# Differential attention on eight cores: the per-group reciprocal root moves from ScalarE to Newton steps on GpSimd

## The chip, the cores and the metric

The kernel runs on all 8 cores of one Trainium2 chip, the same program on each: core n takes sample n and two prompt sequences, 1536 tokens in all. Time is device microseconds of the slowest core. The engines are named as in the profile: PE (TensorE, matmuls; PEld its weight loads), DVE (VectorE), ACT (ScalarE), POOL (GpSimd) and SP (SyncE, which only issues DMAs).

## What is computed

One layer of a diffusion backbone for two request groups. The part that matters here is the differential attention and what follows it, cut from the reference:

```python
def rmsnorm(x, g):
    y = xf * lax.rsqrt(jnp.mean(xf * xf, axis=-1, keepdims=True) + EPS)
    return (y * g.astype(jnp.float32)).astype(x.dtype)
...
        p = jax.nn.softmax(s, axis=-1)
        a = p[:, :, 0] - lam * p[:, :, 1]
        return jnp.einsum('bhqk,bhkd->bhqd', a.astype(v.dtype), v)
...
    o = rmsnorm(o, subg) * (1.0 - lam_init)
    mix = jnp.concatenate([fourier_mix(xf), o], axis=-1) @ w_out
    x = x + gate1 * mix
    h2 = rmsnorm(x, n2) * (1 + scale2) + shift2
    x = x + gate2 * conv_glu(h2, w_gate, w_up, conv_w, conv_b, w_down)
```

EPS is 1e-6. The `rmsnorm` of `o` runs over the 128 values of one head and one query: that is the reciprocal root of this study.

## The kernel before

Every engine has its own program, and semaphores with constant counts order them. The order of the attention's side work is worked out by a planner at build time in units of attention steps and then stands fixed in each engine's instruction stream.

**The attention loop.** There are 156 steps. In a step PE makes the scores of one key tile against 512 queries for both softmax branches (lines 707 and 708), ACT takes the exponential of 128x1024 scores (line 1018), and PE multiplies the exponentials of a step at least two back with the values (line 728, eight matmuls). The scores of step t wait for the exponential of step t-2, so ACT and PE stay within two steps of each other. The steps form 18 groups (head, block of 512 queries): for each head one group of 12 steps (the sample, "s") and one of 2 steps (the prompts, "p"), groups 0 to 11 in turn, so that the ends of an even group and of the odd one behind it lie two steps apart; then 6 more groups of 12 steps, 12 to 17.

**The end of a group.** After the last step of group g (`end_step[g]`, here E), these parts run, each at a place in its engine's order that the planner gives:
- DVE, `evict` and `combine` (E+0.5): copies of the sums out of PSUM (1221, 1223, 1225), reciprocals (1227), the difference of the two branches (1238, four instructions, `w_r`).
- POOL, "sq" (E+2.5): squares of `w_r`, line 1475.
- DVE, `sum_of_squares` (E+5.7): the sum over 128 values (1244), times the squared softmax reciprocal (1247, into `vv`, 128x4).
- ACT, `rstd_of_group` (behind the exponential of step E+8): logarithm (987) and exponential (989) on 128x4, into `rs`.
- DVE, `scaled` (E+9.5): 1252 (128x4), which waits for `rs`, and 1254 (128x512).
- PE, `transposes` (`tr_step[g]`, E+11 or later): four matmuls into bank 7 of PSUM, line 685.
- DVE, `to_mix`: bank 7 to SBUF (1259).

**Bank 7.** One PSUM bank serves all side work of the attention in a fixed order: the transposes, 16 quarters of the modulation matmuls (658, up to group 9), the output projection of the first of three token blocks in 8 rows j (668, three parts each, from step 99 on), and the sum of squares of these 8 rows (677). Each user waits until the one before has been read out: after transposes that is line 1259, after a row j line 1275 on DVE (`residual`).

**The first block's norm.** For each row j, DVE adds the residual (1275), ACT squares it three steps after the row's last part (1010, `square_x1(0, j)`, into `sq2e`), PE sums the eight squares (677), ACT makes the reciprocal root (981, 983) and DVE normalizes (1290, 1293, eight pairs). All of it is under the attention. After the loop PE runs the output projection of the other two blocks (775), DVE and ACT finish their norms, and the gated channel mixer follows.

**Queues.** POOL issues most DMAs itself, in the same order list `pool_order` as the squares: weights of the modulation ("wa", slots of four), the output projection's weights and a reload of x ("wout"), and the first weights of the channel mixer ("gux").

Of the kernel before, what the change touches and what calls it, by code (L numbers as in the profile page):

```python
# [8 lines left out]
BF16 = mybir.dt.bfloat16  # L9
AF = mybir.ActivationFunctionType  # L10
# [14 lines left out]
def build_nc():  # L25
# [31 lines left out]
    with es:  # L57
        def sb(name, shape, dt=F32):
            return es.enter_context(nc.sbuf_tensor(name, list(shape), dt))

        def sem(name):
            return es.enter_context(nc.semaphore(name))
# [94 lines left out]
        tsc = [carve(oS + i * 128 + 112, [128, 4]) for i in range(2)]  # L157
        oS += 256
# [64 lines left out]
        f_ss, f_vv, f_ln, f_rs, f_t = sem("f_ss"), sem("f_vv"), sem("f_ln"), sem("f_rs"), sem("f_t")  # L223
# [119 lines left out]
        while g < NG - 1 or len(op_parts) < 9:  # L343
# [9 lines left out]
            else:  # L353
# [22 lines left out]
        pool_order = sorted([(end_step[g] + 2.5, "sq", g) for g in range(NG)]  # L376
                            + [(ada_step[n - 4] + 0.9, "wa", n) for n in range(4, 16)]
# [490 lines left out]
        def act_program(h):  # L868
# [116 lines left out]
            def rstd_of_group(g):  # L985
                h.wait_ge(f_vv, g + 1)
                h.activation(out=rs[g % 2], in_=vv[g % 2], func=AF.Ln, scale=1.0 / 128, bias=epsc[:]).then_inc(f_ln, 1)
                h.wait_ge(f_ln, g + 1)
                h.activation(out=rs[g % 2], in_=rs[g % 2], func=AF.Exp, scale=-0.5).then_inc(f_rs, 1)

# [9 lines left out]
            def square_x1(i, m):  # L1000
                h.wait_ge(x1_ok, 8 * i + m + 1)
                if i == 0:
                    h.wait_ge(av_mm, u_p + 1)
                    dst = sq2e[m]
                else:
                    n = 8 * (i - 1) + m
                    if n >= 3:
                        h.wait_ge(ss2_mm, 1 + n - 2)
                    dst = sq2[n % 3]
                h.activation(out=dst, in_=x[blocks[i]][:, m, :], func=AF.Square).then_inc(sq2_ok, 1)  # L1010

            for t in range(NA):
                E = E_r[t % NE]
                pr = pairs[t % 2]
                h.wait_ge(qk_mm, t + 1)
                if t >= NE:
                    h.wait_ge(av_mm, t - NE + 1)
                h.activation(out=E.rearrange("p c n -> p (c n)"), in_=ps_all[:, pr[0] * 512: pr[0] * 512 + 1024],  # L1018
                             func=AF.Exp, scale=0.125).then_inc(e_ok, 1)
                for g in range(NG - 1):  # L1020
                    if ln_at[g] == t:
                        rstd_of_group(g)
                for j in range(8):
                    if t == op_parts[j][2] + 3:
                        square_x1(0, j)
                if t == ss_parts[2]:
                    rstd_of_block(0)
# [8 lines left out]
            for m in range(8):  # L1036
                square_x1(1, m)
                if m == 2:
                    rstd_of_group(NG - 1)
# [34 lines left out]
        def dve_program(h):  # L1074
# [166 lines left out]
            def sum_of_squares(g):  # L1241
                s_ = g % 2
                h.wait_ge(f_sq, g + 1)
                h.tensor_reduce(out=ssq[s_], in_=wsq[s_], axis=mybir.AxisListType.X, op=ALU.add).then_inc(f_ss, 1)
                h.wait_ge(f_ss, g + 1)
                h.wait_ge(f_rsq, g + 1)
                h.tensor_tensor(out=vv[s_], in0=ssq[s_], in1=rsq[s_], op=ALU.mult).then_inc(f_vv, 1)

            def scaled(g):
                s_ = g % 2  # L1250
                h.wait_ge(f_rs, g + 1)
# [127 lines left out]
        def pool_program(h):  # L1379
# [82 lines left out]
            for key, what, n in pool_order:  # L1462
# [6 lines left out]
                elif what == "gux":  # L1469
                    h.wait_ge(av_mm, u_p + 1)  # L1470
                    h.dma_start(out=wgx[n], in_=w_gate[n]).then_inc(d_gux[n], 16)
                    h.dma_start(out=wux[n], in_=w_up[n]).then_inc(d_gux[n], 16)
                else:
# [185 lines left out]
```

## Time and profile before

| | |
|---|---|
| median of 3 runs | 765.88 us (764.45 to 766.28) |
| profiled execution, span of its slowest core (core 0) | 765.2 us |
| spans of its other cores | 760.0 to 765.2 us |
| PE busy in that core | 691.3 us (90%) |
| DVE busy | 382.6 us (50%) |
| ACT busy | 357.0 us (47%) |
| POOL busy | 128.5 us (17%) |

The attention lies between about 195 and 384 us of this core. Busy shares over the whole span mix stages with different limits, so the stage is to be read by itself. Matmuls are pipelined and the ends of their records are modelled: a PE instruction's start can be trusted more than its duration.

### The profile page before, as it was taken

Reading aid. Unit: us, or ns where it says so; the run is one execution under the profiler, and the core shown is the slowest. Engines: PE = TensorE matmul, PEld = TensorE weight load, DVE = VectorE, ACT = ScalarE, POOL = GpSimd, SP = SyncE. Lnnn points to the kernel's source line nnn. Section 1 sums busy time; section 2 is a strip of 40 time slices with the busy share of each in tenths; the row PEclk is TensorE's granted clock in tenths of the full one; section 3 lists DMA queues with packets and bytes.
Section 4 is the critical chain, followed back from the end, with each engine's and each line's share of the span. In section 5 each row is a group of like instructions: output and inputs, shape, how many; then the busy total and the mean of one; then the engine's idle time right before and its main releaser. Section 6 shows DMA issues by size and latency. Waiting matters only on the chain.

```text
span 765.2 us, 13221 instructions; the slowest of 8 cores (760.0 to 765.2 us)
## 1 busy us (share of the span) xinstructions
PE 691.3 (90%) x4522; PEld 343.6 (45%) x4522; DVE 382.6 (50%) x682; ACT 357.0 (47%) x466; POOL 128.5 (17%) x178
## 2 busy tenths in 40 slices
PE   1339799999798998999799999999999999999998
PEld 0124354454465665555444444444444444444443
DVE  0342836566357767444676755555555555211111
ACT  2327546556888899888825533333233333000000
POOL 6001225356222213010013001110011000000000
PEclk9859999999989999999999999999999999999999
DMA  8999813812595619600009903322333122311111
GB/s 236 158 203 211 171 44 60 202 48 92 88 157 93 111 27 177 128 3 1 1 2 159 158 1 55 51 38 52 55 56 56 34 43 39 82 66 55 53 59 55
DMA packets 29600, 64.64 MB, mean 84 GB/s; under 512 B 5344, under 2 KB 12896, under 8 KB 28384
## 3 DMA queue, kind: packets, MB, share of 16 engines
q0 software_dynamic: 20640, 50.34, 37.2%
q1 hardware_dynamic: 8896, 13.46, 5.2%
q8 instruction: 39, 0.64, 0.4%
q14 instruction: 25, 0.20, 0.1%
HBM read 93.15 MB, written 9.44 MB: 134 GB/s over the span
## 4 chain that ended last, share of the span: by engine, by line
PE 75%; DVE 9%; DMA 5%; issue 5%; ACT 4%; POOL 1%; DVEq 0%; another core or an unknown queue 0%; ACTq 0%; POOLq 0%
PE ps_all L864 15%; PE ps_all L815 14%; PE ps_all L826 14%; PE ps_all L510 8%; PE ps_all L728 7%; DMA arena<-w_ada 5%; PE ps_all L707 4%; PE ps_all L612 3%; ACT arena L1018 2%; PE ps_all L775 2%; PE ps_all L668 2%; DVE arena L1290 2%; PE ps_all L610 1%; DVE arena L1238 1%; PE ps_all L519 1%
## 5 line engine op out<-in xcount | busy, mean ns | idle before, releaser
L1018 ACT ACTIVATE arena<-ps_all 128x1024 bf16<-128x1024 f32 x156 | 151.2, 1026 | 20.1 <-PE ps_all L708 19.5
L864 PE MATMUL ps_all<-arena 128*128 128x512 bf16 x528 | 114.1, 379 | 0.0
L826 PE MATMUL ps_all<-arena 128*128 128x512 bf16 x504 | 112.4, 379 | 0.8 <-DVE arena L1361 0.8
L815 PE MATMUL ps_all<-arena 128*128 128x512 bf16 x504 | 112.4, 379 | 0.7 <-DVE arena L1303 0.7
L728 PE MATMUL ps_all<-arena 128*128 128x129 bf16 x1248 | 97.3, 223 | 2.7 <-issue 1.4
L728 PEld LDWEIGHTS ps_all<-arena 128*128 128x128 bf16 x1248 | 72.2, 98 | 35.3 <-issue 34.5
L510 PE MATMUL ps_all<-arena 128*128 128x512 bf16 x336 | 82.6, 391 | 5.1 <-DVE arena L1124 3.8
L864 PEld LDWEIGHTS ps_all<-arena 128*128 128x128 bf16 x528 | 51.6, 98 | 62.4 <-issue 0.3
L826 PEld LDWEIGHTS ps_all<-arena 128*128 128x128 bf16 x504 | 49.3, 98 | 60.5 <-issue 1.2
L815 PEld LDWEIGHTS ps_all<-arena 128*128 128x128 bf16 x504 | 49.3, 98 | 60.4 <-issue 1.2
L1071 ACT ACTIVATE arena<-arena 128x1536 f32<-128x1536 f32 (+1 forms) x22 | 31.3, 1424 | 84.4 <-DVE arena L1364 75.6
L707 PE MATMUL ps_all<-arena 64*128 64x512 bf16 (+1 forms) x168 | 60.9, 374 | 6.8 <-ACT arena L1018 5.6
L1375 DVE SCALAR_TENSOR_TENSOR arena<-ps_all,mods,arena 128x512 f32<-128x512 f32 x24 | 18.0, 751 | 93.6 <-PE ps_all L864 93.6
L708 PE MATMUL ps_all<-arena 64*128 64x512 bf16 (+1 forms) x168 | 61.4, 377 | 0.0
L1368 DVE TENSOR_TENSOR arena<-arena,ps_all 128x512 bf16<-128x512 f32 x63 | 39.6, 683 | 37.2 <-ACT arena L1071 37.2
L1357 DVE SCALAR_TENSOR_TENSOR arena<-ps_all,vec,arena 128x1023 f32<-128x1023 f32 x22 | 28.2, 1282 | 58.6 <-ACT arena L1068 55.9
L510 PEld LDWEIGHTS ps_all<-arena 128*128 128x128 bf16 x336 | 33.2, 100 | 46.1 <-issue 11.8
L1063 ACT ACTIVATE arena<-ps_all,vec 128x1024 f32<-128x1024 f32 x22 | 26.5, 1203 | 48.5 <-PE ps_all L815 48.5
L1160 DVE SCALAR_TENSOR_TENSOR arena<-ps_all,vec,arena 128x512 f32<-128x512 f32 (+1 forms) x36 | 26.9, 748 | 29.0 <-ACT arena L934 27.5
L1481 POOL DMA_DIRECT2D arena<-w_gate x19 | 10.4, 547 | 161.8 <-PE ps_all L826 153.4
L925 ACT ACTIVATE arena<-ps_all 128x512 bf16<-128x512 f32 x36 | 21.5, 597 | 33.6 <-PE ps_all L510 33.1
L1475 POOL TENSOR_TENSOR arena<-arena 128x512 f32<-128x512 f32 x18 | 19.0, 1056 | 106.2 <-DVE arena L1238 106.2
(155 smaller groups left out, 802.0 us busy)
## 6 DMA issues: line engine op xcount, KB each, us to landing
arena<-w_ada POOLq DMA_DIRECT2D x24, 512.0 KB, 8.2
arena<-xT POOLq DMA_DIRECT2D x3, 2048.0 KB, 12.3
yT<-arena SPq DMA_DIRECT2D x24, 256.0 KB, 2.1
arena<-w_gate POOLq DMA_DIRECT2D x22, 256.0 KB, 3.9
arena<-w_up POOLq DMA_DIRECT2D x22, 256.0 KB, 4.6
arena<-w_down POOLq DMA_DIRECT2D x8, 704.0 KB, 7.9
arena<-xT POOLq DMA_DIRECT2D x8, 512.0 KB, 34.6
arena<-w_in POOLq DMA_DIRECT2D x3, 1024.0 KB, 36.9
```

Source lines behind the costliest of these rows:

```text
L510: ins = h.matmul(bank(pj_banks[u % 4]), win_slots[g][:, k, mc * 128:(mc + 1) * 128], hT[:, k, b * 512:(b + 1) * 512], start=(k == 0), stop ...
L707: h.matmul(bank(pr[0], n, c0), kt[0:64, :], q[0:64, :], start=True, stop=True)
L708: ins = h.matmul(bank(pr[1], n, c0), kt[64:128, :], q[64:128, :], start=True, stop=True)
L728: ins = h.matmul(o_region(r), E[:, r // 4, qb * 128:(qb + 1) * 128], v_tile(g, ti, qb), start=first and r % 3 == 0, stop=last, skip_group_ ...
L815: ins = h.matmul(bank(ffn_bank(f, b)), wg(f)[:, k, :], hT[:, k, b * 512:(b + 1) * 512], start=(k == 0), stop=(k == 7))
L826: ins = h.matmul(bank(ffn_bank(f, 3 + b)), wu(f)[:, k, :], hT[:, k, b * 512:(b + 1) * 512], start=(k == 0), stop=(k == 7))
L864: ins = h.matmul(bank(down_bank(j)), wd[d_][:, f, :], uT[:, f, b * 512:(b + 1) * 512], start=(f == 0), stop=(f == NFC - 1))
L1018: h.activation(out=E.rearrange("p c n -> p (c n)"), in_=ps_all[:, pr[0] * 512: pr[0] * 512 + 1024], func=AF.Exp, scale=0.125).then_inc(e_o ...
L1071: h.activation(out=t1[:, 0:cols], in_=t1[:, 0:cols], func=AF.Silu).then_inc(si_ok, 1)
L1160: h.scalar_tensor_tensor(out=dst, in0=src_, scalar=gcol, in1=ln_r[v % 2], op0=ALU.mult, op1=ALU.mult).then_inc(qn_ok, 1)
L1357: h.scalar_tensor_tensor(out=t1[:, 1:1024], in0=gs[:, 0:1023], scalar=w0, in1=t1[:, 1:1024], op0=ALU.mult, op1=ALU.add).then_inc(cv_ok, 1)
L1368: h.tensor_tensor(out=uT[:, f, b * 512:(b + 1) * 512], in0=t1[:, b * 512:(b + 1) * 512], in1=bank(ffn_bank(f, 3 + b)), op=ALU.mult).then_i ...
```

## The change

The logarithm and the exponential on ACT per group are gone. DVE's `sum_of_squares` gets two more instructions of 128x4 behind line 1247 (which now also divides by 128): one adds EPS, one makes a first guess of the reciprocal root from the bits of the number read as an integer. Each waits for the one before. Then POOL refines the guess by three Newton steps of four instructions each, 12 instructions of 128x4, each waiting on the semaphore of the one before. The block stands in POOL's order at E+6.4. `scaled` on DVE stays at E+9.5 and now waits for the twelfth. The squares of the first block's rows move from ACT, three steps after a row's last part, to POOL at 1.6 steps after it. They take part in POOL's order among the "sq" and Newton blocks; ACT keeps the squares of the other two blocks.

```diff
--- before.py
+++ after.py
@@ -7,6 +7,7 @@
 
 F32 = mybir.dt.float32
 BF16 = mybir.dt.bfloat16
+I32 = mybir.dt.int32
 AF = mybir.ActivationFunctionType
 ALU = mybir.AluOpType
 
@@ -155,6 +156,7 @@
         vv = [carve(oS + i * 128 + 80, [128, 4]) for i in range(2)]
         rs = [carve(oS + i * 128 + 96, [128, 4]) for i in range(2)]
         tsc = [carve(oS + i * 128 + 112, [128, 4]) for i in range(2)]
+        nrt = [sb("nrt%d" % i, [128, 4])[:] for i in range(2)]
         oS += 256
         xn2e = carve(oS, [128, 512])
         oS += 2048
@@ -220,7 +222,7 @@
         qk_mm, e_ok, av_mm, s_ones = sem("qk_mm"), sem("e_ok"), sem("av_mm"), sem("s_ones")
         o_mm, o_ev = sem("o_mm"), sem("o_ev")
         f_rz, f_rho, f_rsq, f_w, f_sq = sem("f_rz"), sem("f_rho"), sem("f_rsq"), sem("f_w"), sem("f_sq")
-        f_ss, f_vv, f_ln, f_rs, f_t = sem("f_ss"), sem("f_vv"), sem("f_ln"), sem("f_rs"), sem("f_t")
+        f_ss, f_vv, f_ve, f_y0, f_nr, f_t = sem("f_ss"), sem("f_vv"), sem("f_ve"), sem("f_y0"), sem("f_nr"), sem("f_t")
         f_on, f_tr, f_ok = sem("f_on"), sem("f_tr"), sem("f_ok")
 
         op_mm, x1_ok, sq2_ok, ss2_mm = sem("op_mm"), sem("x1_ok"), sem("sq2_ok"), sem("ss2_mm")
@@ -374,6 +376,8 @@
                            + [(ss_parts[2] + 3.5 + 1.5 * k, "h2", k) for k in range(8)])
 
         pool_order = sorted([(end_step[g] + 2.5, "sq", g) for g in range(NG)]
+                            + [(end_step[g] + 6.4, "newton", g) for g in range(NG)]
+                            + [(op_parts[j][2] + 1.6, "x1sq", j) for j in range(8)]
                             + [(ada_step[n - 4] + 0.9, "wa", n) for n in range(4, 16)]
                             + [(ada_step[15] + 0.9, "wout", 0)]
                             + [(ada_step[15] + 2 + f, "gux", f) for f in range(NX)])
@@ -982,12 +986,6 @@
                 h.wait_ge(ln2_ok, i + 1)
                 h.activation(out=rstd2[i], in_=rstd2[i], func=AF.Exp, scale=-0.5).then_inc(rs2_ok, 1)
 
-            def rstd_of_group(g):
-                h.wait_ge(f_vv, g + 1)
-                h.activation(out=rs[g % 2], in_=vv[g % 2], func=AF.Ln, scale=1.0 / 128, bias=epsc[:]).then_inc(f_ln, 1)
-                h.wait_ge(f_ln, g + 1)
-                h.activation(out=rs[g % 2], in_=rs[g % 2], func=AF.Exp, scale=-0.5).then_inc(f_rs, 1)
-
             def early_linear(f):
                 h.wait_ge(gx_mm, f + 1)
                 h.activation(out=t1x(f), in_=bank(early_bank(f, 0)), func=AF.Identity,
@@ -999,15 +997,10 @@
 
             def square_x1(i, m):
                 h.wait_ge(x1_ok, 8 * i + m + 1)
-                if i == 0:
-                    h.wait_ge(av_mm, u_p + 1)
-                    dst = sq2e[m]
-                else:
-                    n = 8 * (i - 1) + m
-                    if n >= 3:
-                        h.wait_ge(ss2_mm, 1 + n - 2)
-                    dst = sq2[n % 3]
-                h.activation(out=dst, in_=x[blocks[i]][:, m, :], func=AF.Square).then_inc(sq2_ok, 1)
+                n = 8 * (i - 1) + m
+                if n >= 3:
+                    h.wait_ge(ss2_mm, 1 + n - 2)
+                h.activation(out=sq2[n % 3], in_=x[blocks[i]][:, m, :], func=AF.Square).then_inc(sq2_ok, 1)
 
             for t in range(NA):
                 E = E_r[t % NE]
@@ -1017,12 +1010,6 @@
                     h.wait_ge(av_mm, t - NE + 1)
                 h.activation(out=E.rearrange("p c n -> p (c n)"), in_=ps_all[:, pr[0] * 512: pr[0] * 512 + 1024],
                              func=AF.Exp, scale=0.125).then_inc(e_ok, 1)
-                for g in range(NG - 1):
-                    if ln_at[g] == t:
-                        rstd_of_group(g)
-                for j in range(8):
-                    if t == op_parts[j][2] + 3:
-                        square_x1(0, j)
                 if t == ss_parts[2]:
                     rstd_of_block(0)
 
@@ -1035,8 +1022,6 @@
 
             for m in range(8):
                 square_x1(1, m)
-                if m == 2:
-                    rstd_of_group(NG - 1)
             rstd_of_block(1)
             for m in range(8):
                 square_x1(2, m)
@@ -1244,11 +1229,16 @@
                 h.tensor_reduce(out=ssq[s_], in_=wsq[s_], axis=mybir.AxisListType.X, op=ALU.add).then_inc(f_ss, 1)
                 h.wait_ge(f_ss, g + 1)
                 h.wait_ge(f_rsq, g + 1)
-                h.tensor_tensor(out=vv[s_], in0=ssq[s_], in1=rsq[s_], op=ALU.mult).then_inc(f_vv, 1)
+                h.scalar_tensor_tensor(out=vv[s_], in0=ssq[s_], scalar=1.0 / 128, in1=rsq[s_], op0=ALU.mult, op1=ALU.mult).then_inc(f_vv, 1)
+                h.wait_ge(f_vv, g + 1)
+                h.tensor_scalar(out=vv[s_], in0=vv[s_], scalar1=EPS, scalar2=None, op0=ALU.add).then_inc(f_ve, 1)
+                h.wait_ge(f_ve, g + 1)
+                h.tensor_scalar(out=rs[s_].bitcast(I32), in0=vv[s_].bitcast(I32), scalar1=-0.5, scalar2=1597463007.0,
+                                op0=ALU.mult, op1=ALU.add).then_inc(f_y0, 1)
 
             def scaled(g):
                 s_ = g % 2
-                h.wait_ge(f_rs, g + 1)
+                h.wait_ge(f_nr, 12 * g + 12)
                 h.tensor_tensor(out=tsc[s_], in0=rs[s_], in1=rz[s_][:, 0:4], op=ALU.mult).then_inc(f_t, 1)
                 h.wait_ge(f_t, g + 1)
                 h.tensor_tensor(out=on_r[s_], in0=w_r[s_], in1=tsc[s_].unsqueeze(2).to_broadcast([128, 4, 128]), op=ALU.mult).then_inc(f_on, 1)
@@ -1470,6 +1460,22 @@
                     h.wait_ge(av_mm, u_p + 1)
                     h.dma_start(out=wgx[n], in_=w_gate[n]).then_inc(d_gux[n], 16)
                     h.dma_start(out=wux[n], in_=w_up[n]).then_inc(d_gux[n], 16)
+                elif what == "x1sq":
+                    h.wait_ge(x1_ok, n + 1)
+                    h.wait_ge(av_mm, u_p + 1)
+                    h.tensor_tensor(out=sq2e[n], in0=x[2][:, n, :], in1=x[2][:, n, :], op=ALU.mult).then_inc(sq2_ok, 1)
+                elif what == "newton":
+                    y, v, d_ = rs[n % 2], vv[n % 2], nrt[n % 2]
+                    h.wait_ge(f_y0, n + 1)
+                    for r in range(3):
+                        h.tensor_tensor(out=d_, in0=y, in1=y, op=ALU.mult).then_inc(f_nr, 1)
+                        h.wait_ge(f_nr, 12 * n + 4 * r + 1)
+                        h.tensor_tensor(out=d_, in0=d_, in1=v, op=ALU.mult).then_inc(f_nr, 1)
+                        h.wait_ge(f_nr, 12 * n + 4 * r + 2)
+                        h.tensor_scalar(out=d_, in0=d_, scalar1=-0.5, scalar2=1.5, op0=ALU.mult, op1=ALU.add).then_inc(f_nr, 1)
+                        h.wait_ge(f_nr, 12 * n + 4 * r + 3)
+                        h.tensor_tensor(out=y, in0=y, in1=d_, op=ALU.mult).then_inc(f_nr, 1)
+                        h.wait_ge(f_nr, 12 * n + 4 * r + 4)
                 else:
                     h.wait_ge(f_w, 4 * n + 4)
                     h.tensor_tensor(out=wsq[n % 2], in0=w_r[n % 2], in1=w_r[n % 2], op=ALU.mult).then_inc(f_sq, 1)
```

## Rows read from the trace of the kernel before

**Rows 1.** Groups of instructions by line, 195 to 384 us; columns: line, engine, operation, tiles, shape, count | busy us, mean ns | idle before, releasers.
```profile
L1018 ACT ACTIVATE arena<-ps_all 128x1024 bf16<-128x1024 f32 x156 | 151.2, 1026 | 20.1 <-PE ps_all L708 19.5
...
L707 PE MATMUL ps_all<-arena 64*128 64x512 bf16 (+1 forms) x168 | 60.9, 374 | 6.8 <-ACT arena L1018 5.6 <-ACT arena L932 0.4 <-issue 0.3
...
L987 ACT ACTIVATE arena<-arena,epsc 128x4 f32<-128x4 f32 x17 | 5.2, 305 | 0.0
...
L1010 ACT ACTIVATE arena<-arena 128x512 bf16<-128x512 f32 x8 | 5.0, 630 | 0.0
...
L989 ACT ACTIVATE arena<-arena 128x4 f32<-128x4 f32 x17 | 3.5, 206 | 1.6
...
L1252 DVE TENSOR_TENSOR arena<-arena 128x4 f32<-128x4 f32 x17 | 2.7, 160 | 10.7 <-ACT arena L989 10.7
```
**Rows 2.** Single lines of POOL; columns: line, operation, tiles, count: duration ns min/median/max, first and last start us, form.
```profile
L26 POOL MEMSET const-float32-0.0<- x1: 98/98/98, 0.5 to 0.5; 128x1 f32 x1
...
L1412 POOL CAST arena<-arena x24: 600/609/1406, 63.1 to 192.6; 128x512 bf16<-128x512 f32 x24
...
L1425 POOL CAST arena<-arena x4: 814/825/1286, 102.2 to 153.6; 128x768 bf16<-128x768 f32 x4
```
**Rows 3.** Order of time, 388 to 392 us, last group; columns: start us, us, engine, line, operation [idle before].
```profile
388.50 1.14 DVE L1238 SCALAR_TENSOR_TENSOR arena<-arena 128x128 f32<-128x128 f32 x4
...
389.79 1.04 POOL L1475 TENSOR_TENSOR arena<-arena 128x512 f32<-128x512 f32 x1 [15.70 <-DVE arena L1238]
...
390.93 0.69 DVE L1244 TENSOR_REDUCE arena<-arena 128x4 f32<-128x512 f32 x1
```
**Rows 4.** Order of time: scaling on DVE (groups 2, 4, 6, 8, 10, 14), then the PE instruction behind.
```profile
236.72 0.16 DVE L1247 TENSOR_TENSOR arena<-arena 128x4 f32<-128x4 f32 x1 [0.17 <-DVE arena L1244]
...
243.92 0.38 PE L685 MATMUL ps_all<-cbf,arena 128*128 128x128 bf16 x4
...
252.37 0.37 DVE L1247 TENSOR_TENSOR arena<-arena 128x4 f32<-128x4 f32 x1 [0.17 <-DVE arena L1244]
...
259.95 0.33 PE L685 MATMUL ps_all<-cbf,arena 128*128 128x128 bf16 x3
...
268.39 0.37 DVE L1247 TENSOR_TENSOR arena<-arena 128x4 f32<-128x4 f32 x1 [0.17 <-DVE arena L1244]
...
277.08 0.38 PE L658 MATMUL ps_all<-sT,arena 128*128 128x2 bf16 x9
...
284.53 0.16 DVE L1247 TENSOR_TENSOR arena<-arena 128x4 f32<-128x4 f32 x1 [0.17 <-DVE arena L1244]
...
291.10 0.38 PE L685 MATMUL ps_all<-cbf,arena 128*128 128x128 bf16 x4
...
301.02 0.43 DVE L1247 TENSOR_TENSOR arena<-arena 128x4 f32<-128x4 f32 x1 [0.17 <-DVE arena L1244]
...
306.63 0.27 PE L685 MATMUL ps_all<-cbf,arena 128*128 128x128 bf16 x2
...
347.83 0.16 DVE L1247 TENSOR_TENSOR arena<-arena 128x4 f32<-128x4 f32 x1 [0.17 <-DVE arena L1244]
...
353.06 0.33 PE L685 MATMUL ps_all<-cbf,arena 128*128 128x128 bf16 x3
```
**Rows 5.** Order of time, 372 to 384 us, group 16 at the end of the attention.
```profile
372.73 1.36 POOL L1475 TENSOR_TENSOR arena<-arena 128x512 f32<-128x512 f32 x1 [14.09 <-DVE arena L1238]
...
373.29 1.07 DVE L1293 TENSOR_SCALAR arena<-arena,G,mods 128x512 bf16<-128x512 f32 x1
...
378.03 0.16 DVE L1247 TENSOR_TENSOR arena<-arena 128x4 f32<-128x4 f32 x1 [0.17 <-DVE arena L1244]
...
382.63 0.69 DVE L1254 TENSOR_TENSOR arena<-arena 128x512 bf16<-128x512 f32 x1
...
383.58 0.38 PE L685 MATMUL ps_all<-cbf,arena 128*128 128x128 bf16 x4 [3.98 <-DVE arena L1254]
```
**Rows 6.** Busy time of one stretch; columns: us, PE, PEld, DVE, ACT, POOL busy (count), granted clock, DMA share, GB/s.
```profile
213.00:216.00 3.00, 3.00 (x34) 1.72 (x32) 1.98 (x7) 2.01 (x3) 1.03 (x1) 0.50 1.07 172
```

## The prediction

> **What bounds the kernel now.** I read the groups of instructions by line for the attention (195 to 384 us) first, because all that the change touches lies there. In [rows 1] ACT's exponentials (line 1018) wait 19.5 us for PE's scores, while PE's scores (707) wait only 5.6 us for ACT. So the attention is bound by PE, and ACT is a near second. The reader is to see that one row gives the most that a faster ACT can return: about 5.6 us, whatever is taken off ACT. The same view shows DVE's line 1252, where a group's reciprocal root is awaited: it stood 10.7 us idle for ACT in 17 groups. The chain from the scaling (1247) to the transposes (685) is thus already a chain of waits, with ACT's two small instructions in it, and what counts is whether its new form still arrives before PE comes to the transposes. Therefore I read next the order of time around each group's end: when 1247 is done, and when PE reaches the instruction that depends on it [rows 4, 5]. After that I looked for prices of small POOL instructions [rows 2, 3], for POOL beside DVE [rows 5], and for the granted clock after a long wait of PE [rows 6].
>
> **What the change takes away.** ACT loses 17 times a logarithm and an exponential, 5.2 + 3.5 us busy and 1.6 us idle between them, and eight squares, 5.0 us: together 15.3 us [rows 1]. PE is the bound, so the cap is its 5.6 us of waits. Several of them stand directly ahead of transposes that the new chain, below, will hold anyway; there the gain is covered and not seen. I take 2 us as gained and keep 0 and 5.6 as ends. The eight squares on POOL cost nothing more: the row's residual comes from DVE long before the eighth square is needed, POOL takes about 1.04 us for such an instruction [rows 3], and POOL is nearly empty then. If that cover were gone, PE would wait one square, 1 us, once.
>
> **What it adds on DVE.** Two more instructions of 128x4 per group, each behind a wait for the one before. Line 1247 is such an instruction: 0.17 us of wait and 0.16 us of work [rows 4], so 2 x 0.33 = 0.66 us per group. In most groups DVE is waiting for PE then; at the end of the attention it is not (group 16, below).
>
> **What a Newton block costs.** No POOL instruction of 128x4 is in the trace, so I bound it. The undisturbed casts of 512 and 768 columns take 600 and 814 ns [rows 2]: (814 - 600)/256 = 0.84 ns a column, which leaves 600 - 512 x 0.84 = 0.17 us that does not depend on columns. To this comes the handover by the semaphore. From DVE to POOL it is 389.79 - (388.50 + 1.14) = 0.15 us, from POOL to DVE 390.93 - (389.79 + 1.04) = 0.10 us [rows 3]. From POOL to POOL I take 0.13. One instruction is 0.17 + 0.13 = 0.30 us and a block 12 x 0.30 = 3.6 us. Lower end: a memset of one column, 0.098 us [rows 2], with the shorter handover: 0.20 us, 2.4 us a block. Upper end: 0.18 us with DVE's own wait of 0.17 [rows 4]: 0.35 us, 4.2 us a block. I take 3.6, since the casts read and write as these instructions do and the memset reads nothing.
>
> **What stands behind it.** The new chain from the end of 1247 is: 0.66 (DVE), 0.15 (to POOL), N for the block, 0.10 (to DVE), 0.95 for 1252 and 1254 (0.16 and 0.69 with 0.10 between) [rows 1, 5], and 0.25 from there to PE's transposes (383.58 against 382.63 + 0.69) [rows 5]. That is N + 2.1 us. Groups 0 to 11 come in pairs, an even one and an odd one two steps later, whose scalings end about 1 us apart. POOL has one queue, so the odd block starts when the even one ends, and the odd group's transposes come no sooner than 2N + 2.1 us behind the even group's 1247. With N = 3.6 that is 9.3 us. Against the time at which PE now executes the odd transposes [rows 4]:
> - groups 2 and 3: 236.72 + 0.16 + 9.3 = 246.2 against 243.92: 2.3 us late;
> - groups 4 and 5: 252.74 + 9.3 = 262.0 against 259.95: 2.1 us;
> - groups 8 and 9: 284.69 + 9.3 = 294.0 against 291.10: 2.9 us;
> - groups 10 and 11, whose scalings came late: 301.45 + 9.3 = 310.75 against 306.63: 4.1 us;
> - groups 6 and 7: the odd transposes have room, but DVE stands at 1252 of group 7 ahead of group 6's bank 7 read-out, for which PE's next modulation quarter waits: 268.76 + 0.66 + 0.15 + 7.2 + 0.1 + 0.95 + 0.8 = 278.6 against 277.08: 1.6 us (the read-out taken as long as 1254, 0.69 us, with a handover of 0.10);
> - groups 0 and 1: the same form, but room enough but for a few tenths: nothing charged.
>
> From group 12 on the groups stand alone. Only group 14 is short: behind its 1254 DVE has a residual row of the same 512 columns (0.7 us) which frees bank 7 for its transposes: 347.99 + 2.1 + 3.6 + 0.7 = 354.4 against 353.06: 1.4 us.
>
> At the end, group 16, PE already waits 3.98 us for DVE [rows 5], because DVE is busy without a break with the first block's norm (1290, 1293). The 0.66 us go straight on the end. The block itself starts at 379.0 and, undisturbed, would end at 382.6, before DVE comes to it (1252 stands about 0.3 us ahead of 1254's 382.63, and 0.66 are added: 383.0). But it is not undisturbed: in [rows 5] one square on POOL beside these lines took 1.36 us instead of the 1.04 of [rows 3], and a 1293 that began meanwhile ended only 0.27 us behind it (373.29 + 1.07 against 372.73 + 1.36). Six such DVE instructions lie between. If each lets only one POOL instruction pass, six remain, 1.8 us, and DVE itself loses six times 0.1. So group 16 costs 0.7 to 3.0 us; I take 1.7.
>
> The Trainium skill bears on this place (SBUF — State Buffer, section "Who interferes with whom"): VectorE and GpSimd share one pair of SBUF ports as an exclusive lock, and whichever comes second stands still until the other is done, also where VectorE merely has two SBUF inputs. The stretched pair of rows agrees with it. By that rule the group would cost its upper 3.0 us and the total would be 1.3 us more.
>
> **POOL's other work.** The block also stands ahead of DMAs in POOL's queue: quarters of the modulation weights wait up to two blocks (7 us), and so do the output projection's weights behind group 9's. PE, which uses them, is late by the same pairs' stalls, and the weights are asked for well ahead; I charge nothing. Without that cover the projection's first row would wait some 1 to 2 us. In the last group DVE's wait sits between residual rows that PE needs only two units later, so nothing there.
>
> **Sum.** 2.3 + 2.1 + 2.9 + 4.1 + 1.6 + 1.4 + 1.7 = 16.1 us lost, 2 us gained: 14 us. Each stall is lost for good, as PE is the bound and nothing behind it runs faster. On the profiled span of 765.2 us this gives 779; the median of the runs is 0.7 us above that span, so 780 us.
>
> **Rivals.**
> 1. *The block is cheap and hides in the wait that DVE had at 1252.* It decides at 0.20 us an instruction, N = 2.4. Then the pairs lose 2N - 7.2 = -2.4 us compared with above: only groups 8 to 11 remain short (0.5 and 1.7 us), group 14 by 0.2 and group 16 by 0.7, together 3.1 us, against some 3 us of ACT waits that are then really gained: about 766 us. At 0.16 us an instruction (1.4 us lost, 3 to 4 gained) it is 763 us. For it: the 0.098 us memset. Against it: the casts' fixed 0.17 us. This is the case that ends on the other side, not slower.
> 2. *PE's longer waits pull the clock down.* After a wait near the attention's start PE ran at a granted share of 0.50, the lower of its two levels (1.2 GHz), for a stretch of which [rows 6] shows 3 us, and a stretch of 3 us at half speed loses up to 1.5 us. Stalls of 3 to 4 us in four places could each bring one or two such stretches: 4 to 10 us more, 784 to 790 us. Against it: the stalls stand some 16 us apart [rows 4], with PE at full work between them.
> 3. *ACT is the real bound, its waits on PE a consequence.* Then 15.3 us come off and the time is 750 us. The 19.5 against 5.6 us speak against it.
>
> **How the numbers follow.** Forecast (stalls of 10 to 20 us, no more clock lost): 0.60, own range 773 to 787. Rival 1 in all its shades, 762 to 769: 0.20. Rival 2: 0.17. Rival 3: 0.03. The range that leaves out 2 in 10: below 766 lie rival 3 and the better part of rival 1, some 0.1; above 791 the upper block price together with clock loss, some 0.1. So 766 to 791. About 0.3% is what a measurement of this kernel can tell from no change: faster than that 0.08, the same 0.13 (both from rivals 1 and 3), slower 0.79.
>
> **What would show it.** In the changed profile: POOL's 128x4 instructions start 0.30 us apart; DVE's 1252 waits for POOL rather than ACT, by more than 10.7 us in total; PE's transposes of groups 3, 5, 9 and 11 have an idle time ahead of them of 2 to 4 us each; exponentials on ACT wait much longer for PE than 19.5 us. The forecast is wrong if the spacing is 0.2 us or less, if PE's idle time ahead of the transposes is not there, or if PE runs long stretches at the lower clock.

## The result, and the profile after

The changed kernel takes 800.0 us (median; 798.98 the fastest) against 766.08 us for the kernel before, a ratio of 1.0447 [1.0428, 1.0467]. It is 34 us slower; 780 us was predicted, with a range of 766 to 791. PE does wait for the block on POOL, as forecast, but the loss is 34 us and not 14. One of the four runs (870.83 us) fell in a slower state, with one die at a lower granted clock; the ratios here and below leave such runs out, and so do the medians of experiments 2, 3, 4, 7 and 8 (here the median without it is 799.63 us). The profiled execution spans 799.3 us on its slowest core.

The groups of instructions by line of the changed kernel, for the attention (195 to 425 us); columns as in [rows 1]:

```profile
L1011 ACT ACTIVATE arena<-ps_all 128x1024 bf16<-128x1024 f32 x156 | 151.6, 1026 | 59.0 <-PE ps_all L712 58.1
...
L711 PE MATMUL ps_all<-arena 64*128 64x512 bf16 (+1 forms) x168 | 65.4, 402 | 4.1 <-ACT arena L1011 3.1 <-ACT arena L936 0.4
...
L1473 POOL TENSOR_TENSOR nrt<-nrt,arena 128x4 f32<-128x4 f32 x51 | 12.6, 247 | 7.7 <-POOL nrt L1471 0.6
L1471 POOL TENSOR_TENSOR nrt<-arena 128x4 f32<-128x4 f32 x51 | 10.6, 208 | 26.5 <-DVE arena L1236 20.6 <-POOL arena L1477 1.0
L1475 POOL TENSOR_SCALAR nrt<-nrt 128x4 f32<-128x4 f32 x51 | 10.6, 208 | 8.2 <-POOL nrt L1473 8.2
L1477 POOL TENSOR_TENSOR arena<-arena,nrt 128x4 f32<-128x4 f32 x51 | 10.2, 201 | 7.6
...
L662 PE MATMUL ps_all<-sT,arena 128*128 128x2 bf16 x256 | 9.1, 164 | 6.4 <-DVE arena L1249 6.3
L689 PE MATMUL ps_all<-cbf,arena 128*128 128x128 bf16 x68 | 7.8, 248 | 24.8 <-DVE arena L1244 22.1 <-DVE arena L1265 2.2 <-DVE mods L1254 0.5
...
L1242 DVE TENSOR_TENSOR arena<-arena 128x4 f32<-128x4 f32 x17 | 2.8, 163 | 43.8 <-POOL arena L1477 43.8
```

PE's transposes in the kernel before (195 to 384 us):

```profile
L685 PE MATMUL ps_all<-cbf,arena 128*128 128x128 bf16 x68 | 6.6, 218 | 5.0 <-DVE arena L1254 4.0 <-DVE mods L1264 1.0
```

Read the first view from the bottom, against [rows 1] and this row. DVE's wait for the reciprocal root was 10.7 us behind ACT and is 43.8 us behind POOL. PE's transposes (line 689) wait 24.8 us instead of 5.0, nearly all of it for the scaling behind that root, and the modulation (662) waits 6.3 us for DVE's read-out. So ACT, at the other end, waits 59.0 us, nearly all of it for PE's scores, instead of 20.1. And the gain: PE's scores wait 4.1 us now, 6.8 before. The four Newton lines are hardly busy (10 to 13 us each in 51 instructions); what counts is their latency, the time from a block's start to its end.

The same kernel in order of time: groups 0 and 1, then the block of group 2 and that of group 3, then group 14, then group 16 at the end; columns as in [rows 4]:

```profile
224.61 0.20 POOL L1477 TENSOR_TENSOR arena<-arena,nrt 128x4 f32<-128x4 f32 x1
225.42 0.61 POOL L1441 DMA_DIRECT2D arena<-w_ada  x1 [0.60 <-POOL arena L1477]
226.05 0.21 POOL L1471 TENSOR_TENSOR nrt<-arena 128x4 f32<-128x4 f32 x1
...
230.20 0.16 DVE L1242 TENSOR_TENSOR arena<-arena 128x4 f32<-128x4 f32 x1 [4.25 <-POOL arena L1477]
230.46 0.69 DVE L1244 TENSOR_TENSOR arena<-arena 128x512 bf16<-128x512 f32 x1
231.07 0.75 DVE L1249 TENSOR_SCALAR arena<-ps_all,lam_t 128x512 bf16<-128x512 f32 x1
...
232.07 0.56 PE L662 MATMUL ps_all<-sT,arena 128*128 128x2 bf16 x16 [3.47 <-DVE arena L1249]
...
240.79 0.16 DVE L1232 SCALAR_TENSOR_TENSOR arena<-arena 128x4 f32<-128x4 f32 x1 [0.18 <-DVE arena L1229]
...
241.65 0.20 POOL L1471 TENSOR_TENSOR nrt<-arena 128x4 f32<-128x4 f32 x1 [2.27 <-DVE arena L1236]
...
242.00 0.20 POOL L1473 TENSOR_TENSOR nrt<-nrt,arena 128x4 f32<-128x4 f32 x1
...
245.88 0.20 POOL L1471 TENSOR_TENSOR nrt<-arena 128x4 f32<-128x4 f32 x1 [0.20 <-POOL arena L1477]
246.05 0.69 DVE L1244 TENSOR_TENSOR arena<-arena 128x512 bf16<-128x512 f32 x1
246.22 0.57 POOL L1473 TENSOR_TENSOR nrt<-nrt,arena 128x4 f32<-128x4 f32 x1
...
247.00 0.38 PE L689 MATMUL ps_all<-cbf,arena 128*128 128x128 bf16 x4 [2.17 <-DVE arena L1244]
...
250.12 0.20 POOL L1477 TENSOR_TENSOR arena<-arena,nrt 128x4 f32<-128x4 f32 x1
...
251.64 0.59 PE L689 MATMUL ps_all<-cbf,arena 128*128 128x128 bf16 x4 [1.45 <-DVE arena L1244]
...
380.47 1.04 POOL L1466 TENSOR_TENSOR arena<-arena 128x512 bf16<-128x512 f32 x1 [0.27 <-POOL arena L1477]
380.58 1.48 DVE L1244 TENSOR_TENSOR arena<-arena 128x512 bf16<-128x512 f32 x1
...
410.96 0.63 POOL L1475 TENSOR_SCALAR nrt<-nrt 128x4 f32<-128x4 f32 x1 [0.16 <-POOL nrt L1473]
...
415.56 0.16 DVE L1242 TENSOR_TENSOR arena<-arena 128x4 f32<-128x4 f32 x1 [1.90 <-POOL arena L1477]
...
416.77 0.58 PE L689 MATMUL ps_all<-cbf,arena 128*128 128x128 bf16 x4 [6.79 <-DVE arena L1244]
```

An instruction works 0.20 us and the next starts 0.35 us after it (242.00 - 241.65). The block of group 2 runs from 241.65 to the start of group 3's at 245.88; group 3's ends at 250.12 + 0.20, and PE's transposes of group 3 start at 251.64, 1.32 us later. PE waited twice in this pair, 2.17 and 1.45 us. What the other rows show comes up below.

Where the 34 us lie, stretch by stretch, is best read on a core whose trace of before has no lower-clock stretch in the attention ahead of the last wait (core 5, span 760.0 us before, 793.3 after; its one stretch there, 6.8 us long, starts at 375.9 us, in the wait for group 16). From the first eviction of one group's values (line 1221 before, 1206 after) to that of another, the changed kernel is longer by:

```
stretch, groups          0-2   2-4   4-6   6-8   8-10  10-12  12-15  15 to the feed-forward    sum
what is late in it       0/1   2/3   4/5   6/7   8/9   10/11  14     16
measured, us             3.8   5.3   4.3   3.3   4.2   6.0    3.7    3.4                       34.0
predicted, us            0     2.3   2.1   1.6   2.9   4.1    1.4    1.7   (gain: -2.0)        14.1
```

### The profile page after: what moved, and what is told of

Same layout as the page of the kernel before. It is cut to its first block, busy times and chain, and to the rows that moved or that the text cites. A ratio compares the mean times of both kernels' runs of the same rounds, so it can differ in the third digit from the quotient of the medians.

```text
span 799.3 us, 13613 instructions; the slowest of 8 cores (793.3 to 799.3 us)
## 1 busy us (share of the span) xinstructions
PE 703.7 (88%) x4464; PEld 352.4 (44%) x4522; DVE 391.0 (49%) x718; ACT 347.9 (44%) x422; POOL 183.7 (23%) x402
## 4 chain that ended last, share of the span: by engine, by line
PE 68%; DVE 10%; issue 8%; POOL 6%; DMA 5%; ACT 2%; DVEq 0%; POOLq 0%; another core or an unknown queue 0%; ACTq 0%
PE ps_all L868 14%; PE ps_all L819 13%; PE ps_all L830 13%; PE ps_all L514 8%; PE ps_all L732 5%; DMA arena<-w_ada 5%; PE ps_all L711 3%; PE ps_all L616 3%; PE ps_all L779 2%; PE ps_all L672 2%; PE ps_all L614 1%; POOL nrt L1473 1%; DVE arena L1280 1%; POOL nrt L1475 1%; POOL nrt L1471 1%
## 5 line engine op out<-in xcount | busy, mean ns | idle before, releaser
L732 PE MATMUL ps_all<-arena 128*128 128x129 bf16 x1248 | 105.5, 235 | 1.0 <-issue 0.6
L732 PEld LDWEIGHTS ps_all<-arena 128*128 128x128 bf16 x1248 | 79.9, 105 | 36.0 <-issue 35.8
L868 PEld LDWEIGHTS ps_all<-arena 128*128 128x128 bf16 x528 | 51.6, 98 | 62.4 <-issue 0.3
L830 PEld LDWEIGHTS ps_all<-arena 128*128 128x128 bf16 x504 | 49.2, 98 | 60.5 <-issue 1.2
L819 PEld LDWEIGHTS ps_all<-arena 128*128 128x128 bf16 x504 | 49.2, 98 | 60.4 <-issue 1.2
L711 PE MATMUL ps_all<-arena 64*128 64x512 bf16 (+1 forms) x168 | 65.4, 402 | 4.1 <-ACT arena L1011 3.1
L712 PE MATMUL ps_all<-arena 64*128 64x512 bf16 (+1 forms) x168 | 65.6, 403 | 0.0
L514 PEld LDWEIGHTS ps_all<-arena 128*128 128x128 bf16 x336 | 33.6, 102 | 47.7 <-issue 14.4
L1145 DVE SCALAR_TENSOR_TENSOR arena<-ps_all,vec,arena 128x512 f32<-128x512 f32 (+1 forms) x36 | 26.9, 749 | 28.2 <-ACT arena L938 26.6
L1402 POOL CAST arena<-arena 128x512 bf16<-128x512 f32 x24 | 15.5, 645 | 77.7 <-DVE arena L1145 76.2
```

What stands on the lines that cost most here:

```text
L514: ins = h.matmul(bank(pj_banks[u % 4]), win_slots[g][:, k, mc * 128:(mc + 1) * 128], hT[:, k, b * 512:(b + 1) * 512], start=(k == 0), stop ...
L711: h.matmul(bank(pr[0], n, c0), kt[0:64, :], q[0:64, :], start=True, stop=True)
L712: ins = h.matmul(bank(pr[1], n, c0), kt[64:128, :], q[64:128, :], start=True, stop=True)
L732: ins = h.matmul(o_region(r), E[:, r // 4, qb * 128:(qb + 1) * 128], v_tile(g, ti, qb), start=first and r % 3 == 0, stop=last, skip_group_ ...
L819: ins = h.matmul(bank(ffn_bank(f, b)), wg(f)[:, k, :], hT[:, k, b * 512:(b + 1) * 512], start=(k == 0), stop=(k == 7))
L830: ins = h.matmul(bank(ffn_bank(f, 3 + b)), wu(f)[:, k, :], hT[:, k, b * 512:(b + 1) * 512], start=(k == 0), stop=(k == 7))
```

## The experiments

**1. The squares alone.** The kernel before, with the eight squares on POOL and none on ACT:

```diff
+ + [(op_parts[j][2] + 1.6, "x1sq", j) for j in range(8)]    # pool_order
- square_x1(0, j)                                            # ACT, j = 0..7
```

> Only the squares of the first block's eight rows move to POOL; the reciprocal root stays on ACT. Theory (the Newton block's length on POOL is the cause, the squares are harmless): the time of the kernel before within 0.3%, 764 to 768 us, PE's wait of 0.5 us ahead of the sum of squares gone. Rival (squares on POOL hold up DVE or POOL's queue): at least 3 us slower than before.

Measured: 764.48 us, ratio 0.9995 [0.998, 1.001]. So the squares alone neither cost nor gain, and the 34 us come with the root, or with the two together.

**2 and 3. No Newton step, and one.** In the changed kernel `for r in range(3)` becomes `range(0)` (the block leaves POOL) or `range(1)`, with the wait in `scaled` set to match:

```diff
- for r in range(3):                  # newton
+ for r in range(1):                  # experiment 2: none
- h.wait_ge(f_nr, 12 * g + 12)        # scaled
+ h.wait_ge(f_nr, 4 * g + 4)          # experiment 2: h.wait_ge(f_y0, g + 1)
```

> The whole change, but with no Newton step: DVE's first guess is used as it is (the refinement is left out, so the root is only a few per cent exact). Theory: with no block on POOL no transposes are late; what is left is 0.66 us on DVE per group and the relief of ACT: 762 to 768 us, and the granted clock as before. Rival (DVE's two added instructions, or the change of place as such): still 10 us or more slower than before.

> The whole change with one Newton step instead of three (two are left out): a block of four instructions, about 1.4 us. Theory (length of the block, twice over for odd groups): the odd chain is 2 x 1.4 + 2.1 = 4.9 us, in time for every pair, so only the end of the attention is 0.7 to 2 us late: 763 to 769 us, no stretches of the lower clock ahead of 380 us. Rival (any instruction on POOL costs by itself, a third of the loss for a third of the block): about 777 us.

Measured: 764.73 us, 0.9993 [0.9974, 1.0011], and 764.12 us, 0.9988 [0.9971, 1.0005]. The groups by line, 195 to 425 us, of the kernel with one step:

```profile
L1011 ACT ACTIVATE arena<-ps_all 128x1024 bf16<-128x1024 f32 x156 | 150.6, 1027 | 26.3 <-PE ps_all L712 25.4
...
L711 PE MATMUL ps_all<-arena 64*128 64x512 bf16 (+1 forms) x168 | 60.4, 371 | 4.2 <-ACT arena L1011 3.3 <-ACT arena L936 0.4
...
L689 PE MATMUL ps_all<-cbf,arena 128*128 128x128 bf16 x72 | 7.1, 223 | 7.5 <-DVE arena L1244 6.4 <-DVE mods L1254 1.1
...
L1242 DVE TENSOR_TENSOR arena<-arena 128x4 f32<-128x4 f32 x18 | 2.8, 158 | 3.6 <-POOL arena L1477 3.6
```

Two things follow. A block of four instructions hides altogether: DVE waits 3.6 us for it, less than it waited for ACT. And 15 us of work off ACT bring nothing that can be measured: PE's scores wait 4.2 us where they waited 6.8, but its transposes wait 7.5 where they waited 5.0, and ACT, which isn't the bound, waits 26.3 us instead of 20.1.

**4. PE kept busy in its waits.** The lower clock was a rival. The changed kernel, with matmuls into bank 7 (overwritten by the transposes behind) ahead of the wait, in the groups whose transposes wait:

```diff
+ def keep_busy(n):
+     for _ in range(n):
+         h.matmul(bank(7), ident, hT[:, 0, 0:512], start=True, stop=True)
...
+ keep_busy({2: 9, 3: 7, 4: 6, 5: 11, 8: 5, 9: 11, 10: 16, 11: 5, 14: 9, 16: 28}.get(g, 0))
```

> The changed kernel, with matmuls into the free bank 7 ahead of the wait for the late transposes (groups 2 to 5, 8 to 11, 14, 16), 5 to 28 of 512 columns each, whose result is overwritten: PE works through most of the time that it would stand still. Nothing else is taken away. Theory of two parts (stalls of some 28 us, and on top a lower clock after them that slows PE's own work by 8 to 10 us): most of the lower-clock stretches vanish and the time falls by 5 to 10 us, to 790 to 795 us. Rival (the stalls alone are the loss; the clock costs nothing since PE waits anyway): 798 to 805 us.

Measured: 797.87 us, 1.0439 [1.0404, 1.0473]. Busy time by stretch of the changed kernel, columns as in [rows 6]:

```profile
224.00:421.00 197.00, 161.04 (x1683) 98.63 (x1692) 110.41 (x302) 129.21 (x134) 76.47 (x236) 0.86 0.32 58
...
247.30:250.70 3.40, 2.89 (x26) 1.78 (x24) 0.92 (x3) 2.05 (x2) 1.79 (x9) 0.56 0.01 2
250.70:254.10 3.40, 2.46 (x16) 1.34 (x16) 2.23 (x4) 1.02 (x1) 0.60 (x1) 0.50 0.47 69
254.10:257.50 3.40, 3.40 (x38) 2.35 (x36) 3.02 (x12) 2.05 (x2) 1.31 (x2) 0.50 0.62 104
```

The same view of the kernel with PE kept busy:

```profile
224.00:421.00 197.00, 174.60 (x1772) 102.86 (x1788) 113.85 (x309) 127.09 (x133) 75.47 (x231) 0.96 0.33 58
```

In the changed kernel PE's two waits ahead of the transposes of groups 2 and 3 are followed by some 10 us at the lower level. Over 224 to 421 us its mean is 0.86; at half speed for the rest that is 0.14 x 197 / 0.5 = 55 us (before: 0.99, 4 us). With PE kept busy it is 0.96, 16 us. So the rival's stretches came, and mostly went. But the time went down by only 1.8 us in the medians and by 2.6 us on core 5 of the profiled executions (793.3 to 790.7); the intervals of the two ratios, 1.0447 and 1.0439, overlap. In group 14 the transposes wait for the read-out of bank 7, and the dummy matmuls stand behind that wait: the stretch from group 14 to 15 became 1.9 us longer than in the changed kernel. Without that the clock would be worth some 4.5 us, by estimate. The theory's 790 to 795 was missed, and the time lies at the rival's lower end of 798: a PE at full clock comes to the transposes earlier and waits for POOL all the same.

**5. Two steps.** `range(2)`, and `h.wait_ge(f_nr, 8 * g + 8)`.

> The whole change with two Newton steps instead of three (one is left out): by the measured 0.34 us an instruction a block of eight takes 2.7 us. Theory (the odd group's chain holds two blocks, and PE loses what exceeds its slack): pairs 2/3, 4/5, 8/9 and 10/11 late by about 1, 1, 1.7 and 2.9 us, group 14 and the end by about 2 together, against 1 to 2 us gained: 769 to 774 us. Rival (loss in proportion to the number of steps beyond the first): half of the 35 us, about 782 us.

Measured: 774.97 us, 1.0141 [1.0126, 1.0155], 1 us above what the theory gave. Its groups by line, 195 to 425 us:

```profile
L689 PE MATMUL ps_all<-cbf,arena 128*128 128x128 bf16 x72 | 7.6, 233 | 14.7 <-DVE arena L1244 13.0 <-DVE mods L1254 0.9 <-DVE arena L1265 0.8
...
L1242 DVE TENSOR_TENSOR arena<-arena 128x4 f32<-128x4 f32 x18 | 2.9, 162 | 23.3 <-POOL arena L1477 23.3
```

The time by steps is 765, 764, 775 and 800 us: the first is free, the second costs 11 us, the third 25 (23 by the ratios, as the kernel before took 1.8 us more when it was measured beside the changed one). That is a latency running out of slack (the time by which a result is ready before its reader comes to it), not an amount of work.

**6. Odd groups back on ACT.** Groups 1, 3, 5, 7, 9 and 11 get their root from ACT's logarithm and exponential, so no block on POOL stands behind another:

```diff
- [(end_step[g] + 6.4, "newton", g) for g in range(NG)]
+ [(end_step[g] + 6.4, "newton", g) for g in range(NG) if g not in ODD]
+ if ln_at[g] == t: rstd_of_group(g)      # ACT, odd g up to 11
```

> Three Newton steps on POOL for the even groups 0 to 10 and for 12 to 17; the odd groups 1 to 11 take logarithm and exponential on ACT again. Theory (POOL's one queue puts the odd block behind the even one): the pairs lose only what the even block is late, about 0.7, 1.5, 1.4, 2.2 and 3.4 us, with 4 to 5 us at groups 14 and 16: 775 to 780 us. Rival (each block costs alike wherever it stands): 12 of 18 blocks, two thirds of the 35 us, about 788 us.

Measured: 782.18 us, 1.0235 [1.0219, 1.0252], between the two. Over groups 0 to 12 the loss falls from 26.9 us to 10.1 (2 to 4 of them 2.1, 10 to 12 still 4.2). So the odd groups' blocks, which stand behind another, are over half of it, and a single block of 4 us is already too late in places.

**7. DVE's order.** DVE's wait for the root of groups 1, 7 and 14 placed behind the read-out that PE needs first:

```diff
+ on_at = {1: tr_step[0] + 0.6, 7: tr_step[6] + 0.6, 14: op_parts[6][2] + 0.6}
- [(end_step[g] + LN_AFTER + 1.5, "on", g) for g in range(NG - 1)]
+ [(on_at.get(g, end_step[g] + LN_AFTER + 1.5), "on", g) for g in range(NG - 1)]
```

> The changed kernel with another order on DVE alone: groups 1, 7 and 14 are scaled behind the read-out of bank 7 (of groups 0 and 6, and behind the residual row 6) and not ahead of it. Theory (DVE's wait for POOL in its order holds up the read-out that PE waits for, 3.5, 2.9 and 2.3 us): 6 to 8 us less than the changed kernel, 791 to 794 us. Rival (the read-out is not what PE waits for there, or the stall turns up a few steps later): 797 to 801 us.

Measured: 795.98 us, 1.0413 [1.0397, 1.043], between the theory's range and the rival's. Group 1's wait in order of time:

```profile
228.40 0.16 DVE L1243 TENSOR_TENSOR arena<-arena 128x4 f32<-128x4 f32 x1 [2.81 <-POOL arena L1478]
228.67 0.69 DVE L1245 TENSOR_TENSOR arena<-arena 128x512 bf16<-128x512 f32 x1
...
229.27 0.55 DVE L1207 COPY arena<-ps_all 128x387 f32<-128x387 f32 x1
...
229.97 2.05 PE L733 MATMUL ps_all<-arena 128*128 128x129 bf16 x16 [2.29 <-DVE arena L1207]
```

The stall moved from the read-out to the eviction (1207), which now stands behind the same wait. Stretch 0 to 2 still costs 3.2 us instead of 3.8; at group 14 PE's wait falls from 2.14 to 1.59 us (core 5). What DVE's queue does to PE is real, but exchanging two of its instructions isn't the cure.

**8. The squares on POOL, the root on ACT, and another order at the end.** This follows from experiment 1 and from group 16's wait in [rows 5]: DVE scales group 16 ahead of the first block's norm rows, and four of those rows move behind the attention:

```diff
+ (end_step[g] + LN_AFTER + 1.5 - (3.3 if g == NG - 2 else 0), "on", g)
- (ss_parts[2] + 3.5 + 1.5 * k, "h2", k) for k in range(8)
+ (ss_parts[2] + 3.5 + 1.5 * k, "h2", k) for k in range(4)
+ if m >= 4: norm2_chunk(0, m)        # between the tail's residual rows
```

> Squares of the first block's rows on POOL, the root on ACT as before, and at the end of the attention DVE scales group 16 ahead of the fifth of the first block's eight normalized rows; rows 4 to 7 are normalized between the residual rows behind the attention. Theory (at the end of the attention PE stands 4 us because DVE's own order is the bound there): 2 to 3.5 us less than before, 761 to 763 us. Rival (PE, once released, waits for DVE's next rows instead): 764 to 767 us.

Measured: 759.85 us, 0.9944 [0.9924, 0.9964], faster than both kernels by a little, and than the theory's 761 to 763. Group 16 in order of time:

```profile
377.43 0.69 DVE L1252 TENSOR_TENSOR arena<-arena 128x512 bf16<-128x512 f32 x1
378.37 0.38 PE L686 MATMUL ps_all<-cbf,arena 128*128 128x128 bf16 x4 [1.32 <-DVE arena L1252]
```

PE waits 1.32 us there, not 3.98 [rows 5]. The rest of the 4 us was not located.

**9. Later transposes.** The test that separates chain from work: every instruction of the changed kernel stays, but for groups 0 to 9 DVE's scaling and PE's transposes are placed later, where the root has arrived:

```diff
- t = end_step[g] + TR_AFTER
+ t = end_step[g] + (TR_AFTER if g > 9 else 16 if g % 2 else 14)
- (end_step[g] + LN_AFTER + 1.5, "on", g)
+ (end_step[g] + (9.5 if g > 9 else 14.2 if g % 2 else 12.2), "on", g)
```

> The changed kernel with every instruction kept; only the places of groups 0 to 9 move in the planner: the scaling on DVE to 12.2 (even) or 14.2 steps (odd) behind the group's end instead of 9.5, the transposes to 14 or 16 steps or later instead of 11. Theory (the block is late against fixed places, nothing else): the 21 us lost from group 0's end to group 10's fall to 2 to 6 us, the losses at groups 10 and 11 and at the end (some 13 us) stay: 780 to 786 us. Rival (POOL's work beside DVE, DVE's added instructions or the queue cost by themselves): 790 us or more.

Measured: 785.2 us, 1.0257 [1.022, 1.0294]. The loss from group 0 to group 10 falls from 20.9 to 4.4 us (stretches -0.4, 0.1, 0.5, 3.1, 1.2), with the same instructions on the same engines. Groups 10 and 11 kept their places, and still wait, in order of time:

```profile
309.99 0.38 PE L689 MATMUL ps_all<-cbf,arena 128*128 128x128 bf16 x4 [3.80 <-DVE arena L1244]
314.57 0.59 PE L689 MATMUL ps_all<-cbf,arena 128*128 128x128 bf16 x4 [1.80 <-DVE arena L1244]
```

**10. The same, and fewer norm rows beside group 16's block:** four of the eight, as in experiment 8.

> As e9_later_transposes, and rows 4 to 7 of the first block are normalized between the residual rows behind the attention and not ahead of group 16's scaling. Theory (at the end the Newton block waits for DVE's instructions of two inputs, and DVE's order puts them ahead): the block of group 16 takes 4.0 to 4.5 instead of 5.9 us, and the time is 2 to 5 us below e9. Rival (PE then waits for the same rows in the tail): the time of e9 within 1 us.

Measured: 783.01 us, 1.0242 [1.0205, 1.0279]. The block of group 16 takes 4.72 us, not 5.91 (the theory gave 4.0 to 4.5), and PE waits 5.6 us behind it, not 6.7. The time is 2.2 us below experiment 9, though the two intervals overlap.

**11. The steps on DVE.** Nine instructions per group on DVE, two of every three fused, and none on POOL:

```diff
+ h.scalar_tensor_tensor(out=d_, in0=y, scalar=-0.5, in1=y, op0=ALU.mult, op1=ALU.mult)
+ h.tensor_tensor(out=d_, in0=d_, in1=v, op=ALU.mult)
+ h.scalar_tensor_tensor(out=y, in0=d_, scalar=1.5, in1=y, op0=ALU.add, op1=ALU.mult)
```

> Three Newton steps on DVE itself, nine instructions in place of twelve (two of them fused), no block on POOL; the squares of the rows on POOL as changed. Theory (what counts is the length of a chain of dependent small instructions and what stands behind it in its queue, not the engine): nine instructions at 0.33 us are 3.0 us per group in DVE's queue, ahead of evictions and read-outs; odd and even stack as on POOL: 785 to 805 us. Rival (POOL itself is the cause: its slow instructions or its lock with DVE): 764 to 772 us.

Measured: 799.59 us, 1.0454 [1.0419, 1.049]. The end of group 3's block in order of time:

```profile
242.57 0.16 DVE L1242 TENSOR_TENSOR nrt<-nrt,arena 128x4 f32<-128x4 f32 x1
242.84 0.16 DVE L1244 SCALAR_TENSOR_TENSOR arena<-nrt,arena 128x4 f32<-128x4 f32 x1
...
243.05 0.16 DVE L1251 TENSOR_TENSOR arena<-arena 128x4 f32<-128x4 f32 x1
243.31 0.69 DVE L1253 TENSOR_TENSOR arena<-arena 128x512 bf16<-128x512 f32 x1
244.26 0.58 PE L688 MATMUL ps_all<-cbf,arena 128*128 128x128 bf16 x4 [4.46 <-DVE arena L1253]
```

Here the instructions stand 0.27 us apart, 2.4 us a block, and still nothing is won: group 2's scaling (1251) now stands in DVE's queue behind group 3's block, and PE waits 4.46 us for it. So POOL as such isn't the cause. The run changes two things, a shorter chain and a worse place, and doesn't price them apart.

## Why the prediction was right in direction and short in size

Three terms of its sum failed: the price of a block (3.6 us; the two blocks of a pair took 8.67 us, not 7.2), the pair 0 and 1, at which it charged nothing (3.8 us), and the 2 us of gain, which did not come. Smaller errors and the clock make the rest.

**The bound: right; ACT's relief: nothing.** PE is the bound. The 2 us gained were not there: the ratios of experiments 1 to 3 lie between 0.9988 and 0.9995, and each interval holds 1. Rival 3 (750 us) falls by the same runs.

**The block's price: the step that failed first.** "One instruction is 0.17 + 0.13 = 0.30 us" was 0.20 + 0.14 to 0.16. An undisturbed block is 4.03 us rather than 3.6, near the upper end of 4.2. The odd block is 4.4: its second instruction takes 0.57 us (246.22) beside group 2's scaling on DVE (246.05), a meeting that the prediction saw for group 16 alone. From 241.65 to 250.32 the two take 8.67 us against 7.2 charged; the rest of the chain, 0.70 us ahead (from line 1232's end at 240.95) and 1.32 behind, came as predicted (0.81 and 1.30). That is 1.4 us in each of five pairs, 7 us in all.

**The chain itself holds.** It is 0.70 + 8.67 + 1.32 = 10.7 us. From the end of line 1247 to the odd group's transposes core 5 has 6.28, 7.21, 6.40 and 5.17 us in the kernel before (pairs 2/3, 4/5, 8/9 and 10/11). The differences are 4.4, 3.5, 4.3 and 5.5 us; the stretches lost 5.3, 4.3, 4.2 and 6.0. The prediction read these times on core 0, where pair 2/3 has 7.04 us: 0.8 us too much, while the other three agree.

**Pair 0 and 1, "nothing charged": wrong, 3.8 us.** PE's modulation (662) waits 3.47 us at 232.07 for the read-out of group 0 (1249), which DVE holds back behind its 4.25 us wait for group 1's root. The prediction saw this queue for groups 6 and 7. Two things were missed. POOL issues a DMA of the modulation weights between the two blocks (225.42), and group 1's block starts 1.24 us behind the end of group 0's. And the room was read from core 0, which spent part of the time just ahead at the lower clock [rows 6]: from the end of group 0's line 1247 to group 2's first eviction it has 9.0 us, core 5 only 7.8, 1.2 us less. The sentence that charged POOL's DMAs nothing looked at DMAs behind the blocks, not between them.

**Group 14: 1.4 us predicted, 2.2 at its transposes.** (The recorded term is 354.4 - 353.06 = 1.3, as that of pair 6/7 is 1.5; neither rounding matters.) The block took 0.4 us more. The square that the change puts right behind the block starts with DVE's scaling (380.47 and 380.58), which takes 1.48 us instead of 0.69. So the squares cost nothing alone (experiment 1), but 0.8 us here, a meeting of two parts of the change; it occurs in groups 12 to 14.

**Group 16: 1.7 predicted, upper end 3.0, measured 2.8** (6.79 us of wait against 3.98). Four of its twelve instructions are stretched to 0.5 to 0.65 us by the norm rows, and the block takes 5.93 us. By the Trainium skill (SBUF — State Buffer, "Who interferes with whom") a VectorE instruction with two SBUF inputs and a GpSimd instruction that reads SBUF shut each other out. This case's rows agree with it: 0.20 us stretched to 0.57 beside a two-input instruction (246.22 beside 246.05). The upper 3.0 us should have been taken as the likeliest value.

**The clock (rival 2): happened, but its price was wrong.** It was put at 4 to 10 us on top; the lower-clock stretches were longer than it assumed (55 us), and cost some 2 to 4.5 us (experiment 4). A slower PE shortens its own waits, where POOL's chain decides. Where no wait follows, the lower clock counts in full: on core 5 the last 2.6 us of a stretch at 0.50 (to 330.2) lie in group 12 to 13, which takes 16.72 us instead of 15.48, with no wait of PE above 0.25 us in it.

**The sum again.** 14.1 + 7 (pairs) + 0.8 (pair 2/3's room) + 3.8 (pair 0/1) + 0.8 (group 14) + 1.1 (group 16) + 2 (no gain) = 29.6 us, and 2.6 to 4.5 for the clock make 32 to 34 of 34.0. The clock's share is the least certain of these. The formula was also short in experiment 5, where a block is 8 x 0.345 = 2.8 us: it gives about 6 us without a gain, and 10.7 came. There the excess lies mostly in pair 2/3 (3.0 us on core 5 against 0.6, 1.8 of them waits of PE) and in pair 0/1 (1.1 us against nothing). That speaks against rival 1 as well, whose block of 2.4 us was given 3.1 us, but no run has a block of that length: the 1.4 us of one step hide, 2.8 us don't.

**What would show it.** The spacing was 0.35, not 0.30; DVE's wait and ACT's wait came as described. PE's idle time ahead of the transposes came too, but it is split between the even and the odd group: in groups 2 and 3 it is 2.17 and 1.45 us, where the prediction looked for 2 to 4 us ahead of the odd one alone. One of its own signs of being wrong came as well: PE ran long stretches at the lower clock.

## What to carry to other kernels

A chain of tiny dependent instructions costs its count times work plus handover, here 0.35 us each on POOL, however little the engine is busy; put that number beside the slack at the consumer, count the chain twice where two share a queue, and read the slack from an undisturbed core. Taking work off an engine that isn't the bound (15 us off ACT) brought nothing here, while a latency that grew beyond its slack was lost each time. Where the chain can't be shortened, place its consumer later: that gave back 16 of 21 us with no instruction changed.

## What was not expected of the hardware

- POOL's 128x4 instruction takes 0.20 us and hands on to itself in 0.15; DVE's dependent 128x4 instructions follow each other in 0.27 us (experiment 11).
- A 128x512 instruction on DVE takes 1.48 us instead of 0.69 when a square on POOL begins 0.11 us ahead of it.
- 55 us of PE at the lower level of its clock (1.2 GHz) cost some 2 to 4.5 us by estimate (experiment 4), since PE waited in between.
